# Two feed-forward layers on one core: token sums spread among the plain blocks, PSUM banks in rotation, parts of 6, 8 and 8 blocks, and one weight addition moved to GpSimd

## The diff under test

1. `DOWN_BLOCKS` is (6, 8, 8) in place of (8, 7, 7). The buffers `hh` and `hl` keep room for 8 blocks. The first part now holds the four plain blocks and only two pairs.
2. `bank_set` and the new `down_tile` let the banks of a pair and the tiles of the down side go round in one rotation, and the waits of PE follow it: the first pair of a later part waits for the copies of 5 tiles, its second product for 7, the next pairs for 7 and 8. Waits that guarded all of a pair now stand at the product that needs them, among them the wait for the `tl` of the first pair.
3. The DVE work on token sums is cut into single steps (`token_sum`, `token_lo`) and put between the steps of the plain blocks (`up_plain`). ACT casts `th` behind block 1 in place of ahead of `silu` of block 2.
4. `x_mean_square` stands ahead of block k = 4 of the fourth tile in place of k = 6, in all stages.
5. The third addition of weights of each pair is done by GpSimd (`weight_sum`), with a semaphore of its own, `s4_ready`. ACT's cast of the pair's fourth chunk, DVE's next `weight_sums` and SP's reload of the raw buffers wait for it.

The computation stays the same, and PE issues the same number of matmuls.

```diff
-DOWN_BLOCKS = (8, 7, 7)
+DOWN_BLOCKS = (6, 8, 8)
-FIRST = (0, 8, 15, 22)
+FIRST = (0, 6, 14, 22)
...
-        def bank_set(f, g):
-            i = 0 if (FIRST[g + 1] - 1 - f) % 2 else 3
-            return i, i + 1, i + 2
+        def bank_set(f):
+            q = f - PLAIN
+            i = (0, 4, 2)[q % 3]
+            return i, i + 1, 2 if q == 0 else 6 + q % 2
+        def down_tile(g, d):
+            x = (0, 2, 1)[(FIRST[g + 1] - 1 - PLAIN) % 3]
+            y = {0: 2, 2: 1, 1: 0}[x]
+            return (y, {0: 2, 2: 1, 1: 0}[y], 3, x)[d % 4]
...
-                    if k == 6:
+                    if k == 4:
                         x_mean_square(L, hq)
...
                 if f == PLAIN:
                     pe.wait_ge(gate_ready.sem, gate_ready.at(L, n + f - 1))
                     pe.wait_ge(h_ready.sem, h_ready.at(L, n + f - 1))
-                    pe.wait_ge(tl_ready.sem, tl_ready.at(L, 4 * s + 3))
...
-                elif f < FIRST[g] + 2:
-                    pe.wait_ge(yp_ready.sem, yp_ready.at(L, (2 * s + g) * KT))
+                elif f < FIRST[g] + 3:
+                    pe.wait_ge(yp_ready.sem, yp_ready.at(L, (2 * s + g - 1) * KT + (5, 7, 8)[f - FIRST[g]]))
...
                 product(a, G, 1, xh[:, 0:4, 0], xl[:, 0:4, 0], True, False).then_inc(pr_done.sem, 1)
+                if f == PLAIN:
+                    pe.wait_ge(tl_ready.sem, tl_ready.at(L, 4 * s + 1))
+                elif f == PLAIN + 1:
+                    pe.wait_ge(h_ready.sem, h_ready.at(L, n + f - 1))
+                elif f == FIRST[g]:
+                    pe.wait_ge(yp_ready.sem, yp_ready.at(L, (2 * s + g - 1) * KT + 7))
+                else:
+                    pe.wait_ge(cs_ready.sem, cs_ready.at(L, 2 * (k - 1)))
                 product(c, G, 0, th[:, 2], tl[:, 2], True, False).then_inc(used.sem, 1)
...
-                ve.wait_ge(sum_ready.sem, k + 2)
-                ve.tensor_tensor(rq[:, 3, :], rq[:, 1, :], rq[:, a12, :], ALU.add).then_inc(sum_ready.sem, 1)
...
+            def weight_sum(L, s, f):
+                G = L * X_ALL + up_at(s, f)
+                a12 = natural(G)[1]
+                if fast_count(G):
+                    po.wait_ge(lo.sem, last_fast(G) + 4)
+                po.wait_ge(loaded[loads[G][0][0]].sem, 16 * loads[G][0][1])
+                po.wait_ge(sum_ready.sem, 2 * fast_count(G) + 2)
+                po.tensor_tensor(rq[:, 3, :], rq[:, 1, :], rq[:, a12, :], ALU.add).then_inc(s4_ready.sem, 1)
```

More of the change, by code:

```diff
@@ L1322, in seed @@
             def seed(L, s, g, d):
-                act.activation(T(d % 4), y_ff[:, d], ACT.Copy).then_inc(seeded.sem, 1)
+                act.activation(T(down_tile(g, d)), y_ff[:, d], ACT.Copy).then_inc(seeded.sem, 1)
             def token_hi(L, s, n, dst, src, at):
@@ L1341, in up @@
                     if f < PLAIN:
-                        if f == 2 and PLAIN < FT:
-                            for n, i in enumerate((2, 1, 0)):
-                                token_hi(L, s, n, th[:, i], tf[:, i], (4, 3, 2)[n])
                         silu(L, s, f)
@@ L1386, in up @@
                 if g:
-                    act.wait_ge(cs_ready.sem, cs_ready.at(L, 2 * (s * FAST + last - PLAIN) + 2))
-                    for d in range(1, 4):
-                        seed(L, s, g, d)
+                    act.wait_ge(cs_ready.sem, cs_ready.at(L, 2 * (s * FAST + last - PLAIN) + 1))
+                    seed(L, s, g, 2)
+                    seed(L, s, g, 3)
                 h_hi(L, s, last, g)
@@ L1396, in down_part @@
                     act.wait_ge(used.sem, G + 1)
-                    act.activation(y_ff[:, d], T(d % 4), ACT.Copy).then_inc(yp_ready.sem, 1)
+                    act.activation(y_ff[:, d], T(down_tile(g, d)), ACT.Copy).then_inc(yp_ready.sem, 1)
                     if g and d < 4:
@@ L1893, in token_sums, with up_plain @@
                       .then_inc(tl_ready.sem, 1)
+            def up_plain(L, s, f):
+                G = L * X_ALL + up_at(s, f)
+                if f == 0:
+                    weight_lo(G + 4)
+                    gate(L, s, f, T(plain_at(f, 0)))
+                    weight_lo(G + 5)
+                    h_plain(L, s, f, 0)
+                    token_sum(L, s, 0)
+                    h_lo(L, s, f, 0)
+                    token_sum(L, s, 1)
+                elif f == 1:
+                    gate(L, s, f, T(plain_at(f, 0)))
+                    weight_lo(G + 4)
+                    h_plain(L, s, f, 0)
+                    token_sum(L, s, 2)
+                    h_lo(L, s, f, 0)
+                    token_sum(L, s, 3)
+                    weight_lo(G + 5)
+                elif f == 2:
+                    gate(L, s, f, T(plain_at(f, 0)))
+                    weight_sums(L, s, PLAIN)
+                    weight_lo(G + 4)
+                    token_lo(L, s, 0)
+                    token_sum(L, s, 4)
+                    h_plain(L, s, f, 0)
+                    token_lo(L, s, 1)
+                    h_lo(L, s, f, 0)
+                    weight_lo(G + 5)
+                else:
+                    gate(L, s, f, T(plain_at(f, 0)))
+                    weight_lo(G + 4)
+                    token_lo(L, s, 2)
+                    h_plain(L, s, f, 0)
+                    weight_lo(G + 5)
+                    h_lo(L, s, f, 0)
@@ L1929, in up @@
                     ve.tensor_tensor(sq[:, u, 1], sq[:, u, 1], acc[:, u], ALU.subtract).then_inc(cs_ready.sem, 1)
-                if last >= PLAIN:
-                    x0, i = L * X_ALL + down_at(s, g), bank_set(last, g)[0]
-                    gate(L, s, last, psum[:, i:i + 2, 0:HALF])
-                    weight_lo(x0 + 2)
-                    h_fast(L, s, last)
-                    weight_lo(x0 + 3)
-                    h_lo(L, s, last, g)
+                x0, i = L * X_ALL + down_at(s, g), bank_set(last)[0]
+                gate(L, s, last, psum[:, i:i + 2, 0:HALF])
+                weight_lo(x0 + 2)
+                h_fast(L, s, last)
+                weight_lo(x0 + 3)
+                h_lo(L, s, last, g)
             def down_part(L, s, g):
@@ L2560, in _ @@
                 po.memset(qbd[:], 0.0).then_inc(qz_ready.sem, 1)
+                for f in range(PLAIN, FT):
+                    weight_sum(L, 1, f)
                 steps.end()
```

131 lines of the change are left out of this document (59 added, 72 removed).

## What the kernel has to compute

```python
def _swiglu(x, wg, wu, wd):
    return (jax.nn.silu(x @ wg) * (x @ wu)) @ wd

def _layer(x, pe, w, cache):
    f1 = _swiglu(_rms(x, w['g_f1_pre']), w['w_f1_gate'], w['w_f1_up'], w['w_f1_down'])
    x = x + 0.5 * _rms(f1, w['g_f1_post'])
    ymix, st = _token_mixing(_rms(x, w['g_mix_pre']), w, cache)
    x = x + _rms(ymix, w['g_mix_post'])
    f2 = _swiglu(_rms(x, w['g_f2_pre']), w['w_f2_gate'], w['w_f2_up'], w['w_f2_down'])
    x = x + 0.5 * _rms(f2, w['g_f2_post'])
    ...
```

## The kernel as it stood

| | us |
|---|---|
| median of 3 runs | 2420.68 |
| lowest and highest run | 2418.98 and 2424.27 |
| the profiled execution, its own time | 2419.02 |
| its span, first to last instruction | 2417.1 |
| PE busy in the span | 2287.2 (95%) |
| DVE, ACT, POOL busy | 1565.8, 1140.7, 9.3 |
| mean granted TensorE clock | 0.971 |

### Its profile

One profiled execution on the slowest core, in us unless ns is written; L12 is line 12 of the kernel. 1 busy time (PEld: TensorE's weight loads), 2 busy tenths in 40 slices (PEclk: granted clock), 3 DMA queues, 4 the chain that ended last, 5 costly groups with the idle time before them and its releaser, 6 DMA issues.

```text
span 2417.1 us, 42972 instructions
## 1 busy us (share of the span) xinstructions
PE 2287.2 (95%) x18074; PEld 2192.4 (91%) x18074; DVE 1565.8 (65%) x2543; ACT 1140.7 (47%) x1917; POOL 9.3 (0%) x18
## 2 busy tenths in 40 slices
PE   7999999999899999999999999999998999999997
PEld 6999999998678999999889999999985789999996
DVE  5838486664548838485687475766655488484856
ACT  4536464341345536465555354644314455364653
POOL 0000000000000000000000000000000000000000
PEclk9999999999899999999999999999998999999998
DMA  4223232221552222232223232322216423232321
GB/s 157 88 79 102 92 103 78 88 85 37 220 220 76 95 93 94 91 101 93 80 75 106 71 108 85 97 71 89 76 55 268 180 79 105 71 108 86 115 71 55
DMA packets 74527, 244.14 MB, mean 101 GB/s; under 512 B 14424, under 2 KB 16736, under 8 KB 74336
## 3 DMA queue, kind: packets, MB, share of 16 engines
q1 hardware_dynamic: 74336, 241.39, 30.2%
HBM read 234.48 MB, written 6.88 MB: 100 GB/s over the span
## 4 chain that ended last, share of the span: by engine, by line
PE 82%; DVE 9%; ACT 6%; issue 2%; DMA 1%; SPq 0%; DVEq 0%; ACTq 0%
PE psum L667 33%; PE psum L694 31%; PE psum L684 7%; PE psum L1016 2%; DVE wl L1765 2%; DMA rq<-in_weights 1%; PE psum L1079 1%; ACT wh L1278 1%; DVE x L1814 1%; PE psum L1113 1%; PE psum L1051 1%; ACT th L1328 1%; PE psum L884 0%; PE psum L1027 0%; PE psum L871 0%
## 5 line engine op out<-in xcount | busy, mean ns | idle before, releaser
L1765 DVE TENSOR_TENSOR wl<-rq,wh 128x1024 fp32r<-128x1024 f32 (+3 forms) x508 | 559.8, 1111 | 364.5 <-ACT wh L1278 230.5
L694 PE MATMUL psum<-xh,wh 128*128 128x272 f32 x1152 | 334.4, 290 | 25.4 <-DVE tl L1888 19.7
L694 PE MATMUL psum<-xh,wl 128*128 128x272 f32 x1152 | 335.6, 291 | 0.0
L694 PE MATMUL psum<-xl,wh 128*128 128x272 f32 x1152 | 334.3, 290 | 0.0
L1273 ACT CAST wh<-rq 128x1024 fp32r<-128x1024 f32 (+1 forms) x288 | 266.3, 941 | 132.5 <-PE psum L694 95.0
L1278 ACT CAST wh<-rq 128x1024 fp32r<-128x1024 f32 (+3 forms) x220 | 215.2, 980 | 207.0 <-DMA rq<-in_weights 83.7
L667 PE MATMUL psum<-xh,wh 128*128 128x272 f32 x1168 | 252.7, 298 | 12.8 <-DVE wl L1765 8.5
L667 PE MATMUL psum<-hh,wh 128*128 128x272 f32 x1240 | 257.5, 289 | 0.4
L667 PE MATMUL psum<-hl,wh 128*128 128x272 f32 x1240 | 256.0, 288 | 0.0
L667 PE MATMUL psum<-hh,wl 128*128 128x272 f32 x1240 | 255.3, 287 | 0.0
L694 PE MATMUL psum<-th,wl 128*128 128x272 f32 x864 | 251.3, 291 | 0.0
(11 more groups left out here) (297 smaller groups left out, 4349.4 us busy)
## 6 DMA issues: line engine op xcount, KB each, us to landing
rq<-in_weights SPq DMA_DIRECT2D x276, 512.0 KB, 3.5
rq<-in_weights SPq DMA_DIRECT2D x64, 448.0 KB, 3.3
kv<-in_kc SPq DMA_DIRECT2D x32, 672.0 KB, 8.2
kv<-in_vc SPq DMA_DIRECT2D x32, 672.0 KB, 6.6
rq<-in_weights SPq DMA_DIRECT2D x16, 320.0 KB, 4.0
rq<-in_weights SPq DMA_DIRECT2D x8, 384.0 KB, 4.7
x<-in_x SPq DMA_DIRECT2D x4, 544.0 KB, 6.8
out_x<-x SPq DMA_DIRECT2D x8, 272.0 KB, 2.1
```

Of the source, the lines that this page charges most:

```text
L694: ins = pe.matmul(psum[:, bank, 0:HALF], w, r, start=first and b == 0 and n == 0, stop=last and b == 3 and n == 2, skip_group_check=True)
L1765: ve.tensor_tensor(dst, whole, top.bitcast(F32), ALU.subtract).then_inc(lo.sem, 1)
```

## Expected

PE was taken as the bound, busy 2287 of 2417 us, leaving 130 us of idling and low-clock stretches to win. Savings of 32.4 us from 2419.0 gave 2386.6; the runs' median lies 1.7 higher, so 2388, range 2380 to 2400.

## Timing with the edit

The kernel now needs 1.5% less time.

The changed kernel takes **2383.89 us** (median of four runs, 2383.26 to 2384.11) where the kernel before takes 2420.73: a ratio of 0.9846, 95% interval 0.9828 to 0.9863. Measured again in a later comparison it came to 2382.76 against 2418.48, 0.9853 (0.9837 to 0.9869). The forecast was 2388, range 2380 to 2400. The profiled execution took 2383.26 us with a span of 2381.5, so 35.6 us of span are gone where 32.4 were forecast.

The account below looks back on a forecast made before the run.

Parts of the forecast that it names:

- The mean square: Token scale 1.50 us earlier in every stage; PE at block 2 at 43.84; four mixing and PLE waits disappear, 3.3 us.
- The first pair: In each FFN, PE's `tl` wait becomes 2.7 us of idling inside the pair; 16.6 us saved in all.
- The low clock behind it: PE's half-rate clock in four stretches behind the first pairs is gone: 7.3 us saved, the lower end nothing.
- rival (b): The clock behind the first pairs stays low because 2.7 us of idling are enough: 2395 us, chance 0.20.
- Starts of later parts: The rotation ends PE's eight waits for `y_ff` at later parts: 7.0 us saved.
- What it costs: Wait for `hl` at first down sides, -1.4 us in four FFNs; longer ACT cast before later ones, -0.4 us.
- The tail: Eight blocks in the last part cover more of the joining; may give or take a us, counted as nothing.
- Outside the FFNs: Four PE waits behind the token scale in the mixing and PLE stages disappear: 3.3 us saved.
- The sum: Over the whole kernel, gains of 16.6, 7.3, 7.0 and 3.3 less costs of 1.4 and 0.4: 32.4 us saved.
- Rival (a): DVE 2.6 us later than summed, PE idles 5.3 us inside the pair, clock falls again: 2406 us, chance 0.11.
- Rival (c): GpSimd's addition holds up the pairs from 3.3 us on; at 4.5 us, 45 us slower, 2465; chance 0.06.
- A DVE addition that is moved away buys nothing: In the pairs PE is the bound, DVE busy 53.5 of 63 us, so taking an addition off DVE gains nothing.

Follow-up runs that it names:

- e_b_ms4: The kernel before with only the mean square moved from ahead of block 6 to ahead of block 4: 2410.11 us, ratio 0.996.
- b_s4dve: The changed kernel with the third addition of weights back on DVE: 2382.12 us, ratio 0.985.
- d_tokens: The changed kernel with DVE's three `tl` together behind block 2 and ACT's casts of `th` one block later: 2396.77 us, ratio 0.9913.
- g_early: The changed kernel with `h_plain` of block 3 moved on DVE ahead of a `wl` and the third `tl`: 2378.08 us, ratio 0.9834.
- c_877: The changed kernel with the old parts of 8, 7 and 7 blocks, the rotation of banks kept: 2386.27 us, ratio 0.9865.
- experiment 3: The changed kernel run with parts of 8, 7, 7 in place of 6, 8, 8, rotation kept: 2386.27 us, ratio 0.9865.
- h_pool2: The changed kernel with GpSimd doing its addition twice per pair, only the second signalled: 2413.6 us, ratio 0.9978.
- h_pool3: The changed kernel with GpSimd doing each addition three times in a row: 2456.03 us, ratio 1.0154.

## Review

### Why the prediction was right, point by point

- **The mean square.** Right in place and size: PE starts block 2 at 44.52 (43.84 forecast, and the program is 0.75 us later from its start), waiting 0.30 us for the gate; the `z` and L2514 waits behind the scale are gone. e_b_ms4 gives the step alone, 8.8 to 9.7 us. The sum missed two waits: six go behind the scale and not four, 4.4 us and not 3.3.
- **The first pair, 16.6 us.** The order on DVE decided, as summed. PE's idling inside the pair was forecast at 2.7 us and is 2.78 in all four FFNs. Two parts of that sum were off and cancelled: GpSimd delays the `wl` by 0.8 us where 0.5 was taken (b_s4dve's wait is 0.7 shorter), and the rest of DVE's row was 0.3 us quicker. d_tokens and g_early confirm the chain from both sides.
- **The low clock behind it, 7.3 us.** This is the term of the sum that was wrong, and its size can't be had from one execution. PE's granted clock behind the first pairs, in the two profiled executions of the same changed kernel (the first two rows are of the first execution, the last two of the second; of each the stretch behind the first pair of the second FFN and of the fourth; columns as above):

```profile
796.60:800.40 3.80, 3.80 (x18) 3.80 (x19) 3.19 (x4) 1.95 (x4) 0.00 (x0) 0.55 0.02 8
1974.40:1977.90 3.50, 3.50 (x18) 3.50 (x17) 2.89 (x4) 1.64 (x4) 0.00 (x0) 0.51 0.00 0
```

```profile
796.10:799.90 3.80, 3.80 (x18) 3.80 (x19) 3.19 (x4) 1.95 (x4) 0.00 (x0) 0.55 0.00 1
1971.70:1975.20 3.50, 3.48 (x28) 3.50 (x29) 2.89 (x4) 1.64 (x4) 0.00 (x0) 1.00 0.04 12
```

  The waits are the same to 0.02 us, and behind the fourth the clock was 0.51 once and 1.00 the other time. The first and third ran at 1.00 in both. c_877 has the same four waits and 1.00, 1.00, 0.55 and 0.58 behind them. So at these places 4.2 and 5.9 of the 7.3 us came back: rival (b) was in part right. The prediction's evidence was that two waits of 2.72 us ahead of the projections are followed by full clock; in c_877 the same two waits are followed by half rate (experiment 3), so it could not carry the term. Over the whole span I count the matmuls of 272 columns that start 0.20 to 0.26 us behind the one ahead, and of each what is above 0.125: 51.7 us before, 49.2 and 43.1 in the two executions after, 6 us apart. In the first, new stretches at 749 and 1927 (0.52 and 0.51) took back part of what was won; in the second they were at 1.00.
- **Starts of later parts, 7.0 us.** Right, and a little small: no wait is left there, and PE's step to the pair is 0.13 us in place of 1.00 at each of the eight, 0.87 as summed; 0.1 more comes inside the pair behind it.
- **What it costs.** The first down side loses 0.33 us in each FFN where 0.35 was summed, at the same `hl`. PE's start of each of the eight later down sides is 0.11 us later, 0.9 us in all where 0.4 was summed.
- **The tail, counted as nothing.** It gives 2 x 0.73 us, for the reason named but not priced (experiment 3).
- **Outside the FFNs, 3.3 us forecast.** They gave 9.4 us in the first execution. 4.4 are the six waits, 1.5 the tail, and 0.75 is lost at the start of the program. The 4.3 us left lie between the first and the second FFN of each layer (3.6 and 0.7 us), for the most part where matmuls of the mixing stage go at full rate that went at half rate before. They come with the mean square: e_b_ms4, which has neither the rotation nor the new parts, has 3.6 and 0.8 us there and saves 8.2 us in all these stretches (its profiled execution was the fastest of its five). Why the clock is higher there was not found.
- **The sum.** 32.4 us were forecast and 35.6 and 39.6 measured in the two executions. That the first is this close is partly luck: the first pairs with the clock behind them gave 2.8 us less than summed, and the stretches outside 6.1 more, most of which it had priced nowhere.
- **Rival (a)** did not come: the wait is 2.8 us, not 5.3.
- **Rival (c)** did not decide at 1.29 us, but its point was misplaced, at 3.3 us of addition and as a delay. h_pool2, with 3.26 us of additions per pair, already loses 31 us, and h_pool3, with 5.4 us, loses 74 where that reckoning, 64 pairs x (5.4 - 3.3), would have had 134. What it had wrong is the slack. It read DVE as busy for 8.9 us a pair from 178 to 241 us, where the light last pair of a part is one of six; in steady pairs of the kernel before it is

```profile
933.21:954.33 21.12, 21.12 (x171) 21.12 (x170) 18.81 (x24) 12.92 (x20) 0.00 (x0) 1.00 0.31 100
```

  or 9.4 of 10.56 us. And every addition lengthens an instruction of DVE, while 0.6 us of DVE's idle time per pair can't be used.
- **"A DVE addition that is moved away buys nothing"** was right, and too kind. It was weighed against DVE's busy share, and the cost was looked for in the pairs, where PE is the bound. It is in the first pair, where DVE is.

### What to carry to other kernels

Before an instruction goes to another engine, look at what its old engine does next: if that is a wait, the move saves nothing; and an addition on GpSimd (1.29 us) lengthened the two-input instruction of VectorE beside it by 0.8 us, so the move can cost even where GpSimd has been idle. Slack is to be read from whole steady rounds, not from a mean over a stretch that has lighter ones in it. Work in an in-order queue is worth placing by who waits for it: one `h_plain` ahead of a `tl` and one copy ahead of two splits gave 5.8 us together, one addition put back gave nothing measurable alone, and the three gave 12. And a term that consists of low clock should carry its whole size as uncertainty: two executions of one kernel differed in it by 6 us.

### What the runs showed of the hardware

- GpSimd's addition of 128x512 in f32 takes 1.294 us, DVE's 0.692; beside it a `wl` of 128x1024 takes 2.03 to 2.11 us in place of 1.22 (55 of 72 pairs), and beside a second one directly behind 2.3 (h_pool2). A GpSimd addition that starts beside such a `wl` itself takes 2.16 us (56 of 72 in h_pool2).
- In the pairs of h_pool2 and h_pool3, which DVE's longer instructions stretch to 11.2 and 11.95 us, DVE is busy for 95% (10.60 and 11.35 us). The last 0.6 us are a wait for ACT's split in a chain through PE, ACT and DVE; this belongs to the kernel's order, not to the engine.
- TensorE's granted clock was 0.51 and 0.55 (1.2 GHz for most of the stretch) in stretches of 3.5 and 3.8 us behind some waits of 2.8 us, and 1.00 (2.4 GHz) behind others of the same length in the same place. The length of the wait alone doesn't decide it, and what does was not found.
